# A trunk layer on eight cores: the dense stage in five slots of 4, 4, 4, 2 and 2 tiles instead of four slots of 4

### What is the reference?

```python
rq, rk, rv, rg, sq, sk, sv = jnp.split(x @ w_in, IN_SPLITS, axis=-1)
ro, ret_state = retention(q, k, v, ret_s0, 64)                 # rope, decay, gate left out here
so = stick_breaking_attention(sq, k_all, v_all, pos)
   # valid = k_pos < q_pos; log_fail = where(valid, log_sigmoid(-z), 0)
   # after = reverse cumsum over keys of log_fail, without the key itself
   # a = where(valid, exp(log_sigmoid(z) + after), 0); out = a @ v
mix = jnp.concatenate([ro, so], -1) @ w_o
x = layer_norm(ALPHA * x + mix, ln1_g, ln1_b)
x = layer_norm(ALPHA * x + memory_attention(x, mem_k, mem_v, w_q_mem, w_o_mem), ln2_g, ln2_b)
   # conv_ffn: u = x @ w_up (1024 -> 2 * 2816); c = conv of width 3 over tokens, per channel
   # f = (silu(a) * g) @ w_down, with a, g the halves of c
x = layer_norm(ALPHA * x + f, ln3_g, ln3_b)
```

### Which lines change?

The 16 tiles go into five dense slots of 4, 4, 4, 2 and 2 tiles. SB items follow the slots: an item of a two-tile slot takes two pairs of heads at once, 256 query columns of each, so that its tiles are again [128, 2, 512]. There are 312 items in place of 320. The items between which a dense slot is laid end at 132, 206, 270 and 312; dense slot 4, with two tiles, stands alone at the end. Chunks of the up projection have 256 columns in the two small slots. The remaining parts of the diff replace 512 by the slot's width in the same manner.

```diff
@@ -23,6 +23,9 @@
 WIDE = {"z"}
 HR = 12
 ITEMS_IN_RETENTION = 60
+FIRST_TILE, TILES = (0, 4, 8, 12, 14), (4, 4, 4, 2, 2)
+SLOTS = len(TILES)
+ITEMS_BEFORE = (132, 206, 270, 312)
 
 
 class Quiet:
...
@@ -320,32 +323,41 @@
         i = WI[key]
         return after("%s%d" % (("w" if key[0] == 0 else "ws") if WL[i][5] else "wc", i % 3), i)
 
-    def tiles_of(s):
-        tl = [dict(li=li, n=128, col0=li * 128, misc=False, ti=4 * s + li) for li in range(4)]
-        return tl + ([dict(li=4, n=NM, col0=512, misc=True)] if s == 0 else [])
-
     def sb_items(s):
 
-        blks = [(8 * s + 2 * i + ab, 128 * i, (MA, MB)[ab]) for i in (3, 2, 1, 0) for ab in (1, 0)]
-        blks += [(b, 0, None) for b in range(8 * s - 1, -1, -1)]
-        return [dict(s=s, c=c, blk=b, q0=q0, r0=q0 + (128 if m is MB else 0), mask=m, first=i == 0, last=i == len(blks) - 1, job=(s, c, i))
-                for c in range(4) for i, (b, q0, m) in enumerate(blks)]
+        b0, nt = 2 * FIRST_TILE[s], TILES[s]
+        blks = [(b0 + 2 * i + ab, 128 * i, (MA, MB)[ab]) for i in range(nt - 1, -1, -1) for ab in (1, 0)]
+        blks += [(b, 0, None) for b in range(b0 - 1, -1, -1)]
+        wide = 4 // nt
+        return [dict(s=s, c=c, cs=range(c, c + wide), w=128 * nt, blk=b, q0=q0, r0=q0 + (128 if m is MB else 0), mask=m, first=i == 0,
+                     last=i == len(blks) - 1, job=(s, c, i))
+                for c in range(0, 4, wide) for i, (b, q0, m) in enumerate(blks)]
+
+    def cols(a, it, lo, hi=None):
+        hi = it["w"] if hi is None else hi
+        if len(it["cs"]) == 1:
+            return a[..., lo:hi]
+        if (lo, hi) == (0, it["w"]):
+            return a
+        names = "p a" if len(a.shape) == 3 else "p"
+        a = a.rearrange("%s (c q) -> %s c q" % (names, names), c=2)
+        return a[..., lo:hi]
 
     PAGE = (4, 4, 4, 4, 4, 2)
     MIXED_UP = {(0, "a"): (0, "a"), (3, "a"): (1, "a"), (7, "a"): (2, "a"), (12, "a"): (3, "a"), (15, "a"): (4, "a"), (20, "a"): (5, "a")}
     MIXED_UP.update({(4 * pg, "g"): (pg, "g") for pg in range(6)})
-    ITEMS = [it for s in range(4) for it in sb_items(s)]
+    ITEMS = [it for s in range(SLOTS) for it in sb_items(s)]
     for n, it in enumerate(ITEMS):
         it["n"], it["x"] = n, n % 2
-    SLOT_END = [max(it["n"] for it in ITEMS if it["s"] == s) for s in range(4)]
+    SLOT_END = [max(it["n"] for it in ITEMS if it["s"] == s) for s in range(SLOTS)]
 
     def order_of(s):
 
-        return [4, 0, 1, 2, 3] if s == 0 else [0, 1, 2, 3]
+        return [4, 0, 1, 2, 3] if s == 0 else list(range(TILES[s]))
 
     def dense_units(s):
 
-        lis, order = range(5 if s == 0 else 4), order_of(s)
+        lis, order = range(5 if s == 0 else TILES[s]), order_of(s)
         n = len(order)
         for k in range(n + 2):
             if k < n:
@@ -437,7 +449,7 @@
         out = []
         for k in range(lo, hi):
             it = ITEMS[k]
-            out += [("u", k), ("gap", 1.0 - it["q0"] / 700.0), ("v", k)]
+            out += [("u", k), ("gap", 1.0 - it["q0"] * len(it["cs"]) / 700.0), ("v", k)]
         return out
 
     HN = [32 - 2 * ((b + 1) // 2) for b in range(31)]
@@ -504,12 +516,11 @@
     for n, it in enumerate(range(k0, k0 + 4)):
         PLAN += [("u", it), ("v", it)]
     k0 += 4
-    for s in range(3):
-        k1 = k0 + (len(ITEMS) - k0) // (3 - s)
-        assert k0 > SLOT_END[s] + 1 and (s < 2 or k1 == len(ITEMS))
+    for s, k1 in enumerate(ITEMS_BEFORE):
+        assert k0 > SLOT_END[s] + 1 and (s < SLOTS - 2 or k1 == len(ITEMS))
         PLAN += list(spread([(c, ("d", s) + u) for c, u in dense_units(s)], item_tokens(k0, k1)))
         k0 = k1
-    PLAN += [("d", 3) + u for _, u in dense_units(3)]
+    PLAN += [("d", SLOTS - 1) + u for _, u in dense_units(SLOTS - 1)]
 
 
     def pe_program(pe):
@@ -840,16 +851,19 @@
 
 
         def scores(it):
-            c, q0, blk = it["c"], it["q0"], it["blk"]
-            pe.wait_ge(*after("sqt%d" % c, it["s"]))
-            b = claim("z", "z", *it["job"])
-            for hp in range(2):
-                rs = slice(hp * 64, hp * 64 + 64)
-                ins = pe.matmul(PS[:, b + hp, q0:512], KT[rs, c, blk * 128:(blk + 1) * 128], SQT[rs, c, q0:512],
-                                start=True, stop=False, skip_group_check=True)
+            q0, blk = it["q0"], it["blk"]
+            for c in it["cs"]:
+                pe.wait_ge(*after("sqt%d" % c, it["s"]))
+            b, w = claim("z", "z", *it["job"]), it["w"]
+            for i, c in enumerate(it["cs"]):
+                for hp in range(2):
+                    rs = slice(hp * 64, hp * 64 + 64)
+                    ins = pe.matmul(PS[:, b + hp, i * w + q0:i * w + w], KT[rs, c, blk * 128:(blk + 1) * 128], SQT[rs, c, q0:w],
+                                    start=i == 0, stop=False, skip_group_check=True)
             if it["mask"] is not None:
-                for hp in range(2):
-                    ins = pe.matmul(PS[:, b + hp, q0:q0 + 128], IDENT, it["mask"], start=False, stop=False, skip_group_check=True)
+                for i in range(len(it["cs"])):
+                    for hp in range(2):
+                        ins = pe.matmul(PS[:, b + hp, i * w + q0:i * w + q0 + 128], IDENT, it["mask"], start=False, stop=False, skip_group_check=True)
             ins.then_inc(*mark("z_full", *it["job"]))
 
         def sb():
...
@@ -938,9 +955,9 @@
                 transposes(b, XB[xb_slot[job]], 8, rows).then_inc(*full_mark(*job))
             elif kind == "q":
                 if li == 0:
-                    for t in range(4):
+                    for t in range(TILES[s]):
                         pe.wait_ge(*done("l1T", s, t))
-                feature_rows(("qm", s, li), (s, "w_q", li // 4), li % 4, 0, 512)
+                feature_rows(("qm", s, li), (s, "w_q", li // 4), li % 4, 0, nq)
             elif kind == "qm":
...
...
@@ -1307,18 +1327,19 @@
...
                 exp_of(z_of(ITEMS[k + 1]), 128, *ITEMS[k + 1]["job"])
                 if ITEMS[k + 1]["last"]:
-                    load_queries(it["s"] + 1, it["c"])
+                    for c in it["cs"]:
+                        load_queries(it["s"] + 1, c)
...
...
@@ -1394,10 +1415,10 @@
...
                 act.wait_ge(*full(*job))
-                act.activation(out=cb, in_=PS[:, bank(*job), :], func=AF.Identity, scale=CONVP[:, 2, chunk:chunk + 1],
+                act.activation(out=cb[:, 0:nq], in_=PS[:, bank(*job), 0:nq], func=AF.Identity, scale=CONVP[:, 2, chunk:chunk + 1],
                                bias=CONVP[:, 3, chunk:chunk + 1]).then_inc(*mark("cb", *job))
             elif kind == "gate":
-                ch, n = li, 512
+                ch, n = li, nq
...
@@ -1860,25 +1881,26 @@
...
-                u4, c4 = PS[:, b, :].rearrange("p (t q) -> p t q", t=4), cb.rearrange("p (t q) -> p t q", t=4)
+                nt, t0 = TILES[s], FIRST_TILE[s]
+                u4, c4 = PS[:, b, 0:128 * nt].rearrange("p (t q) -> p t q", t=nt), cb[:, 0:128 * nt].rearrange("p (t q) -> p t q", t=nt)
                 dve.wait_ge(*after("cb", *job))
                 dve.scalar_tensor_tensor(out=c4[:, :, 1:128], in0=u4[:, :, 0:127], scalar=w1, in1=c4[:, :, 1:128], op0=ALU.mult,
...
-                dve.tensor_tensor(out=c4[:, :, 0:2], in0=c4[:, :, 0:2], in1=bnd[:, 4 * s:4 * s + 4, :], op=ALU.add).then_inc(*mark("conv", s, wh, ch))
+                dve.tensor_tensor(out=c4[:, :, 0:2], in0=c4[:, :, 0:2], in1=bnd[:, t0:t0 + nt, :], op=ALU.add).then_inc(*mark("conv", s, wh, ch))
             elif kind == "gate":
-                ch, n = li, 512
+                ch, n = li, 128 * TILES[s]
...
@@ -2030,27 +2053,28 @@
...
-                t = 4 * s + li
+                t = FIRST_TILE[s] + li
                 pool.wait_ge(*after("normed", s, 4, li))
                 dst, rows = (y_s, 64) if li == 4 else (y_o[t * 128:(t + 1) * 128, :], 128)
                 pool.dma_start(out=dst, in_=X[0:rows, li, :]).then_inc(*dma_mark("y%d" % li, s))
-                if s < 3 and li and li < 4:
+                if s < SLOTS - 1 and li and li < 4 and li <= TILES[s + 1]:
                     pool.wait_ge(*after("y%d" % (li - 1), s))
                     load_x(s + 1, li - 1)
-                if s < 3 and li == n - 1:
+                if s < SLOTS - 1 and li == n - 1:
                     load_norm(s + 1, 0)
-                    pool.wait_ge(*after("y3", s))
-                    load_x(s + 1, 3)
+                    if TILES[s + 1] == TILES[s]:
+                        pool.wait_ge(*after("y%d" % (TILES[s] - 1), s))
+                        load_x(s + 1, TILES[s] - 1)
...
```

More of the change, by code:

```diff
@@ L288, in block @@
         WL.append((key, name, WB[name, n], nk, ncols, (name, n)))
-    for s in range(4):
+    for s in range(SLOTS):
         for nm in ("w_o", "w_q"):
@@ L864, in sb_sums @@
             for hp in range(2):
-                ins = pe.matmul(PS[:, b + hp, q0:512], NEGU8, SPT[x][:, hp, q0:512], start=False, stop=it["first"], skip_group_check=True)
```

(58 more changed lines are left out.)

8 lines of the change are left out of this document (4 added, 4 removed).

### What does the profiler show before the change?

How to read it: one execution, slowest core, us unless ns; L and a number is a source line. 1 busy time by engine, 2 the same in 40 slices (tenths; PEclk the granted TensorE clock), 3 DMA queues, 4 the chain that set the end, 5 groups by cost and what they waited for, 6 DMA issues and landing times.

```text
span 2234.0 us, 38633 instructions; the slowest of 8 cores (2219.0 to 2234.0 us)
## 1 busy us (share of the span) xinstructions
PE 1776.1 (80%) x10491; PEld 821.7 (37%) x10676; DVE 1317.5 (59%) x2719; ACT 1432.1 (64%) x2314; POOL 223.3 (10%) x244
## 2 busy tenths in 40 slices
PE   6899587788876777789877878987787888857795
PEld 3455244444432343434333333333233333323342
DVE  2233367567663635776667367565645757474787
ACT  2222343366767686788866978997697989823562
POOL 1000010000000000121210002110000212010231
PEclk9999787899987898999989999999998999978997
DMA  9797674223144352645554112222411221241332
GB/s 169 148 177 180 130 129 85 48 54 72 35 81 133 78 113 64 152 113 136 130 139 160 47 57 79 76 76 78 168 38 58 76 76 57 70 170 54 132 127 92
DMA packets 60397, 226.59 MB, mean 101 GB/s; under 512 B 6992, under 2 KB 24992, under 8 KB 43936
## 3 DMA queue, kind: packets, MB, share of 16 engines
q0 software_dynamic: 20720, 100.00, 23.1%
q1 hardware_dynamic: 35120, 122.01, 15.6%
q10 hardware_dynamic: 4352, 2.10, 0.4%
HBM read 240.57 MB, written 51.25 MB: 131 GB/s over the span
## 4 chain that ended last, share of the span: by engine, by line
PE 42%; DVE 20%; ACT 15%; issue 14%; DMA 7%; DVEq 1%; ACTq 1%; POOL 0%; POOLq 0%; another core or an unknown queue 0%; SPq 0%
PE PS L541 7%; PE PS L906 7%; PE PS L1017 5%; ACT ARENA L1221 4%; PE PS L865 3%; PE PS L898 3%; ACT ARENA L1217 3%; PE PS L869 3%; PE PS L552 2%; PE PS L848 2%; PE PS L884 2%; DMA ARENA<-w_up 2%; DVE ARENA L1870 1%; DVE ARENA L1865 1%; ACT ARENA L1407 1%
## 5 line engine op out<-in xcount | busy, mean ns | idle before, releaser
L906 PE MATMUL PS<-ARENA 128*128 128x512 bf16 (+1 forms) x1684 | 396.4, 386 | 31.3 <-ACT ARENA L1091 10.0
L1217 ACT ACTIVATE ARENA<-PS 128x1024 f32<-128x1024 f32 (+4 forms) x333 | 299.6, 900 | 146.7 <-PE PS L852 67.2
L1315 ACT ACTIVATE ARENA<-PS 128x1024 bf16<-128x1024 f32 (+3 forms) x320 | 287.3, 898 | 74.3 <-PE PS L869 66.9
L1221 ACT ACTIVATE ARENA<-ARENA 128x1024 bf16<-128x1024 f32 (+4 forms) x333 | 310.4, 932 | 1.5
L541 PE MATMUL PS<-ARENA 128*128 128x512 bf16 (+1 forms) x1047 | 266.4, 405 | 18.2 <-DVE ARENA L1444 6.8
L1730 DVE TENSOR_TENSOR ARENA<-ARENA 128x1024 bf16<-128x1024 bf16 (+3 forms) x288 | 177.7, 617 | 143.2 <-ACT ARENA L1221 104.9
L906 PEld LDWEIGHTS PS<-ARENA 128*128 128x128 bf16 x1728 | 168.4, 101 | 238.8 <-issue 65.0
L1017 PE MATMUL PS<-ARENA 128*128 128x512 bf16 (+1 forms) x724 | 181.6, 395 | 26.7 <-DVE ARENA L1884 25.3
L865 PE MATMUL PS<-ARENA,C 128*128 128x512 bf16 (+3 forms) x613 | 175.8, 367 | 17.8 <-ACT ARENA L1221 13.8
L2037 POOL TENSOR_TENSOR ARENA<-ARENA 128x512 f32<-128x512 f32 x88 | 139.0, 1580 | 487.5 <-DVE ARENA L1873 487.4
L1091 ACT ACTIVATE ARENA<-PS 128x512 bf16<-128x512 f32 (+5 forms) x175 | 124.9, 738 | 87.6 <-PE PS L534 63.6
(11 more groups left out here) (198 smaller groups left out, 2189.2 us busy)
## 6 DMA issues: line engine op xcount, KB each, us to landing
ARENA<-w_up SPq DMA_DIRECT2D x30, 1024.0 KB, 4.9
ARENA<-xu POOLq DMA_DIRECT2D x16, 1024.0 KB, 12.3
ARENA<-lnp POOLq DMA_DIRECT2D x24, 512.0 KB, 6.2
ARENA<-w_dn SPq DMA_DIRECT2D x12, 1024.0 KB, 5.2
ARENA<-w_up POOLq DMA_DIRECT2D x10, 1024.0 KB, 10.7
w_up<-ARENA SPq DMA_DIRECT2D x10, 1024.0 KB, 6.8
ARENA<-xo POOLq DMA_DIRECT2D x16, 512.0 KB, 7.0
y_o<-ARENA POOLq DMA_DIRECT2D x16, 512.0 KB, 3.1
```

What stands on the lines that cost most here:

```text
L906: ins = pe.matmul(PS[:, b, 0:n], wslot(*wkey)[:, kc, fc * 128:(fc + 1) * 128], XT[:, kc, c0:c0 + n], start=kc == 0, stop=kc == 7)
L1217: act.activation(out=EXPZ_of(z, rows), in_=z, func=AF.Exp, scale=0.125).then_inc(*mark("expz", *key))
L1221: act.activation(out=sp, in_=EXPZ_of(z, rows), func=AF.Ln, bias=1.0, scale=1.0).then_inc(*mark("sp", *key))
L1315: act.activation(out=ATT[it["x"]][:, :, it["q0"]:512], in_=z_of(it), func=AF.Exp, scale=0.125).then_inc(*read_mark("z", *it["job"]))
```

### How long did it take before?

| what | us |
|---|---|
| median of 3 runs (2232.2 to 2243.47) | 2234.05 |
| the profiled execution, its own time | 2235.94 |
| span of its slowest core (core 2), all cores 2219.0 to 2234.0 | 2234.0 |
| busy on that core: TensorE / ScalarE / VectorE / GpSimd | 1776.1 / 1432.1 / 1317.5 / 223.3 |
| HBM read, written | 240.57 MB, 51.25 MB |

### Faster or slower?

New time over old: 1.0298, so slower.

| | before | the change |
|---|---|---|
| median, us | 2238.76 | 2304.15 |
| ratio, with its 95% interval | 1 | 1.0298 (1.0249 to 1.0347) |
| spans of the eight cores in the profile, us | 2219.0 to 2234.0 | 2281.8 to 2299.3 |
| items in the list | 320 | 312 |
| HBM read, MB | 240.57 | 267.30 |

The kernel is 3% slower: about 66 us, where 4 to 9 us were forecast, and outside the range. (A median can hold disturbed runs; the ratios don't.)

What follows compares the result with a forecast made beforehand. TensorE and ScalarE were taken to nearly bind the overlapped stretch, and chains of norms, softmax and weight loads the last slot. 2234 less 83 plus 94 gave 2245 us, taken as 2243, range 2203 to 2276.

Steps and rivals of the forecast that it cites:

- about 83 us shorter: Last dense slot alone at the end: with two tiles its chain should sum to 182 us instead of 265.
- the first norms: Start of the last slot's chain: should go from about 41 to 28 us.
- the memory attention: Last slot's chain: two of eight steps fewer, so from 59 to 44 us.
- the queries, the up and down projections and the end: Last slot's chain: queries 16 to 8 us, projections 115 to about 80, last down products and norms 34 to 22.
- A weight load does hide behind a matmul of 256 columns: Up projection at half width: a weight load of 101 ns should still hide, though barely.
- attention's matmuls would cost nothing more: Overlapped stretch: attention's columns stay the same, with eight items fewer, about 5 us.
- slower was the likeliest of the three outcomes: Whole kernel: chances 0.31 faster by over 0.5%, 0.28 within 0.5%, 0.41 slower by over 0.5%.
- The stretch beside the items: Stretch where attention items run between dense units (690 to 1972 us): should grow by about 94 us.
- denser dense work: Overlapped stretch: should fill some 15 of the 67 us that the scores wait for ScalarE.
- a fifth slot: Overlapped stretch: the additional slot brings its own norm and weight waits, some 15 us back.
- The work term: Overlapped stretch: two tiles bring 94 us of TensorE time, about 5 for narrower operations, about 5 less for fewer items.
- fixed costs of narrower operations: Overlapped stretch: added fixed costs of the narrower operations, some 5 us on TensorE's path.

### Why was the prediction wrong?

**What held.** The forecast took the last slot, now with two tiles, to become about 83 us shorter: it became 84.9 us shorter (270.5 to 185.6 us, mean of the eight cores). It was right that this slot does not halve and that weights come to stand on its chain (29.2 us in five waits on core 0). Part of the agreement is luck: on that chain the first norms took 38 us where 28 were forecast, 13.6 of them a wait for the residual's input tile, and the memory attention 38 where 44 were forecast; the queries, the up and down projections and the end came within 2 us of their 8, 80 and 22. A weight load does hide behind a matmul of 256 columns, as forecast: on core 1 the query and up projections took 413 us of TensorE in 2144 matmuls over all dense slots, where 1728 took 405. That attention's matmuls would cost nothing more held too: the scores took 96.3 us of TensorE on core 1, before 96.5. And slower was the likeliest of the three outcomes that were weighed, though as a small loss.

**The step that failed.** The stretch beside the items was to grow by 94 us, because its pauses would cancel: denser dense work would fill 15 us of the scores' waits for ScalarE, and a fifth slot would bring 15 us of its own. It grew by 156 us (mean of the eight cores). The filling was even larger, 22 us on core 1 (59.3 to 37.6 us), but the stretch's idle TensorE time rose from 206 to 262.5 us there, by 56, so what the additional slot and the thinner cover of items brought was about 78 us, not 15. By slots the matter is plainer: the first three have 206 us of idle before and after, and the additional slot has 57. The work term, 94 us with 5 more for narrower operations and 5 less for fewer items, was too small by 8: TensorE's busy time in the stretch rose from 1019.7 to 1121.6 us, by 102, while the last slot gave up only 86 (193.0 to 107.4). With 56 and 8 us more the sum would have given 2309 us; measured were 2304.

**The main cause.** A dense slot's time does not follow its tiles, and the change runs one slot more. With one middle slot of four tiles cut into two and two, the last slot left at four tiles and the items shared in proportion to the tiles, the kernel took 2302.8 us, a ratio of 1.0273 (1.0235 to 1.0311) to the kernel before; the change's is 1.0298 (1.0249 to 1.0347). The two halves took 225.5 and 229.9 us where the whole took 399.9. So the cut alone makes a loss about as large as the change's. With a cut already made, moving two tiles in from the end gave nothing net, at the item shares that were run: the last slot's 85 us are spent again beside the items.

**What does not halve.** In the small slot beside items, ScalarE is the one part that the runs show, and it is less than half of it. A copy of 256 columns out of PSUM takes 0.558 us where 512 take 0.773, a gate operation 0.42 where 512 take 0.63. A chunk has two copies and three gate operations, so a two-tile chunk costs 0.66 us more than half of a four-tile one (2 x (0.558 - 0.387) + 3 x (0.42 - 0.315)), 14 us over 22 chunks. In the first twelve chunks of the fourth slot ScalarE is busy 46.75 of 51 us. The window of the change on core 0 that shows it (length, then TensorE, weight loads, VectorE, ScalarE, GpSimd), ScalarE's copy and its first gate operation there, and the same two of a four-tile slot before (count, busy us, mean ns):

```profile
1976.00:2027.00 51.00, 38.62 (x300) 23.35 (x303) 33.42 (x84) 46.75 (x80) 9.96 (x11) 0.99 0.29 101
...
L1418 ACT ACTIVATE ARENA<-PS,CONVP 128x256 f32<-128x256 f32 x23 | 12.7, 558 | 1.4 <-DVE ARENA L1906 1.2
L1426 ACT ACTIVATE ARENA<-ARENA 128x256 f32<-128x256 f32 x10 | 4.2, 420 | 0.0
...
L1397 ACT ACTIVATE ARENA<-PS,CONVP 128x512 f32<-128x512 f32 x23 | 17.8, 773 | 6.1 <-PE PS L906 4.7 <-DVE ARENA L1884 1.4
L1405 ACT ACTIVATE ARENA<-ARENA 128x512 f32<-128x512 f32 x10 | 6.4, 638 | 0.0
```

With these operations cut to 32 columns in the small slots, that slot fell from 227.1 to 213.1 us; with VectorE's taps cut short, or the weight loads cut to an eighth, it stayed at 227.5 and 227.1. That cut takes more away than the 14 us of excess, 19 us of busy ScalarE, and the slot gave 14 back, so the excess itself is worth some 10 us of the slot's 27 above half of a whole one, an estimate from this ratio. The other 17 us were not traced to a cause. The forecast had named these costs ("fixed costs of narrower operations") but priced them at 5 us on TensorE's path, and not on ScalarE's. The Trainium skill, "ScalarE: Activation LUTs", section "What ACT_TABLE_LOAD costs", gives an ACTIVATE 186 ns, 93 ns for each pointer operand and 0.833 ns for each column. An estimate by that page is 585 ns for the copy at 256 columns, with pointers for scale and bias, and 399 for a gate operation; the trace has 558 and 419, and 773 - 558 over 256 columns is 0.84 ns a column. So the slope agrees and the whole durations do within 5%; what is left at no columns is 343 ns for the copy here where the page's terms sum to 372, and the measurement decides.

In the last slot, without items, no one engine has it. The weight loads cut to an eighth gave 8.0 us alone, VectorE's two taps cut to 2 and 3 columns of a tile 4.2 alone, both together 14.6, ScalarE's four operations cut to 32 columns 2.2 alone, and all three 26.6 (185.6 to 159.0). They cover each other, so that removing one shows the next. With all three the slot was still 24 us above half of a four-tile one, although the short operations also lack work that this half has; the chain shows one wait of 13.6 us for the residual's input tile and the norms one after another, but no run took these away.

**Items are not a filler of fixed price.** With the kernel before and only the item counts of the change (68, 74 and 114 beside its three overlapped slots instead of 85, 85 and 86), the time was 2274.5 us, a ratio of 1.0158 (1.0129 to 1.0187). Taking 28 items from two slots gave 33 us, putting them into the third cost 78, where ScalarE's busy time grew by 73. TensorE's idle time in that slot rose to 101 us with no slot added, so the 57 to 78 us that slots leave idle elsewhere are no constant either. So a part of what the change lost can also lie in its shares: fifty items fewer beside its first three slots shortened these by only 71 us. Moving 15 items forward from its small slot made it 16 us slower, not faster: nine of them came beside its first slot and cost 23.9 us there, 2.7 us each, although the kernel before has eight more beside that slot and takes the same 437.7 us (437.9 with the nine). How the 66 us divide between the cut and the shares, and whether a better share exists, stays open.

**The outcome of the forecast.** A small loss was the likeliest case; the loss was 66 us, and 28 us above the upper end of the range. That end left room for some 33 us more than the forecast, against the 56 us of pauses and 8 of work that came.

### What carries over to other kernels?

Before work is cut finer so that a piece of it can overlap, compare the idle time of the bottleneck engine in each stage with the stage's size: if it is nearly the same in large and small stages (here 57 us in a slot of two tiles beside items, 63 to 72 in one of four), a further stage costs nearly a whole one's idle time, and here that and what else did not halve ate the entire gain at the end. Price narrower operations on every engine that paces some stretch, by the durations that the trace has at both widths, not on the bottleneck engine alone. And overlapped work has no single price: 28 items added to a slot that had 86 cost 2.8 us each, taking items from two slots that had 85 gave back 1.0 to 1.3 us each, and nine items added to a slot that had 68 cost 2.7 us each; moving it between stages is not free, and each share has to be timed.

### What did the runs show of the hardware?

- A matmul of 256 columns takes little more than half of one of 512. In the last slot of core 0 the up and query projections have 416 of them in 55.3 us, 0.133 us each, at a granted clock of 0.78; before, 409 of 512 columns took 93.1 us on core 2, 0.228 us each, at 0.86. The weight load of about 0.1 us hides in either.
- Blocks of 1 MB asked for at shorter distance land no sooner: ten blocks of the up projection's weights in the last slot took 5.1 us from issue to landing (median, core 0) where they took 5.2 before, at 155 GB/s over that window instead of 112. With less time between them, the chain has 4.75 to 7.60 us of wait for each of five.
- With 256 columns instead of 512, VectorE's second tap out of PSUM takes 0.479 us instead of 0.742, and with 2 columns of each of two tiles 0.22 us. From 504 to 252 columns that is 1.04 ns a column, so the fixed part of about 0.2 us is as large as the time of some 200 columns.
- The granted clock in the last slot, a mean of stretches at 2.4 and at 1.2 GHz, fell from 0.85 to 0.78, and TensorE's busy share of the slot from 71% to 57% (core 0). No run separated the two.
